# One start offset for every token chunk of the late products' activations

## Chip, cores and metric

One core of one Trainium2 chip. The metric is the device time of one execution in microseconds. The core has a matmul engine (TensorE, PE in the profile; its weight loads are listed as PEld), VectorE (DVE), ScalarE (ACT), GpSimd (POOL), SyncE (SP) and DMA queues. [...]

## The reference, cut to what matters

1088 tokens (1024 of a prompt, 64 of a sample) of width 1024 go through one layer: a token mixer, an output projection, and a gated feed-forward part.

```python
mix = jnp.concatenate([mla_out, ret_out, sb_out], axis=-1) @ p["w_o"][l]
x = x + g1 * mix
h = rmsnorm(x, p["g_norm2"][l]) * (1.0 + sc2) + sh2
up = h @ p["w_up"][l]                      # 1024 -> 2 x 2816
a, b = up[..., :D_FF], up[..., D_FF:]
conv = conv_b + sum(w[j] * a_ext[:, j:j + L] for j in range(3))   # causal, width 3
y = (jax.nn.silu(conv) * b) @ p["w_down"][l]
x = x + g2 * y
```

## The kernel before, in words

Features lie on the 128 partitions and tokens along the free dimension. The 1088 tokens are cut into three chunks, `CHUNKS = [(0, 364), (364, 726), (726, 1088)]`: 364, 362 and 362 columns. A product moves one chunk of activations past a stationary 128x128 tile of weights and sums in one PSUM bank.

Every fp32 product is made of three. Weights and activations are each split into a high part, rounded to the type float32r, and a low part that holds the rest (also float32r); high by high, low by high and high by low are summed. So for each 128 rows of the contraction TensorE loads three stationary tiles (`wt_hi`, `wt_lo`, `wt_hi`) and moves three blocks of columns (`a_hi`, `a_hi`, `a_lo`).

The diff touches the late stages, all after the token mixer:

- **Projection.** `project` (L2095) runs 24 blocks, one for each of the 8 output tiles and 3 chunks. A block is 8 contraction tiles times 3 thirds, 24 matmuls in a row into one bank, all of them on the same chunk. The activations are `a_hi` and `a_lo` (named act_hi and act_lo in the profile), 8 rows of 1088 columns in each partition, written from `mix_raw` by ACT (high, L1209) and DVE (low, L1646).
- **Second norm.** ACT (`h_high`, L934) and DVE (`h_low`, L1422) write the normed activations into the same `a_hi` and `a_lo`.
- **Feed-forward.** 22 tiles of 128 hidden features. `up` (L2131) makes six blocks of 24 matmuls for each tile through `project`: three chunks of the branch a, then three of the branch b (the first tile goes chunk by chunk). Between them stand the parts of `down` (L2155) for the tile before: six parts of 12 matmuls, a part being four (output tile, chunk) pairs of three matmuls each, in the order of `divmod(q, 3)`, so that the chunk changes after every three matmuls. In the last tile alone the order is chunk by chunk. `down` moves `u_hi` and `u_lo`, two slots of 1088 columns, which ACT (`u_high`, L1261) and DVE (`u_low`, L1709) write from `u_val`.

Tiles 2 to 19 run in a loop of two tiles. The order on each engine is written out by hand, with semaphores between engines. SP loads the weight tiles into `wt_raw` three deep; ACT and DVE split them into the six slots of `wt_parts`. DVE adds each product of `down` to the residual (L1718) and frees its bank.

Buffers are laid end to end in SBUF. Those of the late stages all begin 32 bytes beyond a multiple of 64 (`a_hi`, for one, at byte 115,296 of each partition), and a row of 1088 fp32 columns is 4352 bytes, 68 times 64. So in `a_hi`, `a_lo`, `u_hi` and `u_lo` chunk 0 begins 32 bytes beyond a multiple of 64, chunk 1 (1456 bytes on) 16 bytes, and chunk 2 (2904 bytes on) 56 bytes.

```python
last = pe.matmul(out[:, :b - a], ww[:, slot, P * k:P * k + P], aa[:, k, a:b],
                 start=(k == 0 and m == 0), stop=(k == KT - 1 and m == 2))
```

Of the kernel before, what the change touches and what calls it, by code (L numbers as in the profile page):

```python
# [14 lines left out]
F32 = mybir.dt.float32  # L15
F32R = mybir.dt.float32r
ALU = mybir.AluOpType
ACT = mybir.ActivationFunctionType
AX = mybir.AxisListType.X

P = 128
D = 1024
KT = D // P
LP, LS = 1024, 64
T = LP + LS
# [2 lines left out]
ROWS = [P] * 8 + [LS]  # L28
CHUNKS = [(0, 364), (364, 726), (726, 1088)]
CW = 364  # L30
H_MLA, NOPE, ROPE, HV = 8, 64, 32, 64
QD = NOPE + ROPE
QR, KVR = 384, 256
# [6 lines left out]
NF = FF // P  # L40
# [20 lines left out]
def segments(c):  # L61

    return split_run(*CHUNKS[c])


def split_run(a, b):
    return [(a, b, 0)] if b <= LP else [(a, LP, 0), (LP, b, 1)]


def chunk_of(t, runs=CHUNKS):  # L70
# [68 lines left out]
KINDS = [("S", 0), ("M", 0), ("M", 1), ("S", 1), ("M", 2), ("M", 3), ("S", 2), ("M", 4), ("M", 5), ("S", 3),  # L139
         ("M", 6), ("M", 7)]  # L140
UNITS = [(n, kind, h) for n in range(NTILE) for kind, h in KINDS]
FF_SPARE = KT * T - (4 * T + 2 * (T + 4) + T + 2 + 2 * CW + 8 + 4 * NF + 9)
T_LAG = {"M": 2, "S": 5}
EARLY_SPLIT = 103
MIX_STEP = 17
# [10 lines left out]
def down_order(f, q):  # L156

    return (q % KT, q // KT) if isinstance(f, int) and f == NF - 1 else divmod(q, 3)
# [116 lines left out]
def build(nc, I, O, stop_after=None):  # L275
# [4 lines left out]
    with ctx:  # L280
        def sem(name):
            return ctx.enter_context(nc.semaphore(name))

        def sbuf(scope):
            return lambda name, shape, dt=F32: scope.enter_context(nc.sbuf_tensor(name, [P, *shape], dt))
# [3 lines left out]
        bank = [psum[:, i, :] for i in range(8)]  # L289
# [15 lines left out]
        rb = s1("rb", [T])  # L305
        sq_hn = s1("sq_hn", [5 * CW])
        sums_x = s1("sums_x", [NTILE])
# [96 lines left out]
        s4 = sbuf(late)  # L404

        mix_scope = ExitStack()
        mix_raw = sbuf(mix_scope)("mix_raw", [KT, T])
        mix_scope.close()
        u_hi = s4("u_hi", [2, T], F32R)
        u_lo = s4("u_lo", [2, T], F32R)  # L410
        a_ext = s4("a_ext", [2, T + 4])
        conv = s4("conv", [T + 2])
        u_val = s4("u_val", [2, CW])
        f_vec = s4("f_vec", [2, 4])
        conv_out = s4("conv_out", [4, NF])
        fin = s4("final_stats", [FIN_SLOTS, 3])
        spare = s4("spare", [FF_SPARE])
        wt_raw = s4("wt_raw", [RAW_SLOTS, KT * P])
        wt_parts = s4("wt_parts", [WT_SLOTS, 2, KT * P], F32R)
        wt_hi, wt_lo = wt_parts[:, :, 0, :], wt_parts[:, :, 1, :]  # L420
        a_hi = s4("act_hi", [KT, T], F32R)
        a_lo = s4("act_lo", [KT, T], F32R)
        res = s4("residual", [KT, T])
        late.close()

# [1 line left out]
        diag = sq_hn[:, D:D + 3 * P].rearrange("p (a n) -> p a n", a=3)  # L427
        norm_bufs = [dict(x=xT, hi=h_hi, lo=h_lo, rb=rb, hn=sq_hn[:, 0:3 * CW].rearrange("p (a n) -> p a n", a=3)),
                     dict(x=res, hi=a_hi, lo=a_lo, rb=conv,
                          sq=a_ext[:, 0, 0:2 * CW].rearrange("p (a n) -> p a n", a=2),  # L430
                          hn=a_ext[:, 1, 0:3 * CW].rearrange("p (a n) -> p a n", a=3))]
        g_fin = conv[:, 0:D]
# [94 lines left out]
        s_mhi = sem("mix_hi_written")  # L527
        s_mlo = sem("mix_lo_written")
# [13 lines left out]
        s_uh = sem("u_hi_written")  # L542
# [357 lines left out]
        def _(act):  # L900
# [27 lines left out]
            def h_high(n, c):  # L928
                for k in range(KT):
                    j = NH[n] + 8 * c + k  # L930
                    act.wait_ge(s_hn, j + 1)
                    base = NORM_RUNS[n][c][0]
                    for a, b, which in split_run(*NORM_RUNS[n][c]):
                        last = act.activation(norm_bufs[n]["hi"][:, k, a:b],  # L934
                                              norm_bufs[n]["hn"][:, (8 * c + k) % 3, a - base:b - base],
                                              ACT.Identity, bias=mod[:, 24 * n + k, which:which + 1])
                    last.then_inc(s_hhi, 1)
# [74 lines left out]

            h_high(0, 0)
            h_high(0, 1)
            copy_z(0)
            h_high(0, 2)
            copy_z(1)
            copy_z(2)
# [187 lines left out]
            pieces_done(act, ORDER[-1])  # L1206
            for c, k, n in MIX_SPLITS:
                lo, hi = CHUNKS[c]
                act.activation(a_hi[:, k:k + n, lo:hi], mix_raw[:, k:k + n, lo:hi], ACT.Copy).then_inc(s_mhi, 1)  # L1209
            for idx in range(3, 6):  # L1210
                split_hi(1, idx % 3, idx, first=True)
            for j, (d, c) in enumerate(PROJ):
# [43 lines left out]
            def u_high(f, slot, c, first=False):  # L1256
                act.wait_ge(s_u, 3 * f + c + 1)
                if not first and c == 0:
                    act.wait_ge(s_dn, 24 * (f - 1))
                a, b = CHUNKS[c]  # L1260
                act.activation(u_hi[:, slot, a:b], u_val[:, c % 2, :b - a], ACT.Copy).then_inc(s_uh, 1)  # L1261

            def ffn_tile(f, slot, tiles, first=False, early=False):

# [37 lines left out]
        def _(dve):  # L1302
# [112 lines left out]
            def h_low(n, c, k):  # L1415
                bufs = norm_bufs[n]
                j = NH[n] + 8 * c + k
                dve.wait_ge(s_hn, j + 1)
                dve.wait_ge(s_hhi, j + 1)
                base = NORM_RUNS[n][c][0]  # L1420
                for a, b, which in split_run(*NORM_RUNS[n][c]):
                    last = dve.scalar_tensor_tensor(out=bufs["lo"][:, k, a:b],  # L1422
                                                    in0=bufs["hn"][:, (8 * c + k) % 3, a - base:b - base],
                                                    scalar=mod[:, 24 * n + k, which:which + 1],
                                                    in1=bufs["hi"][:, k, a:b].bitcast(F32), op0=ALU.add, op1=ALU.subtract)
                last.then_inc(s_h, 1)

            def norm(n, chunks):
# [45 lines left out]
            for k in range(3):  # L1474
                last = dve.tensor_scalar(w_uq[:, k, :], w_uq[:, k, :], vec_a[:, 80 + k:81 + k], None, ALU.mult)
# [167 lines left out]
            for i, (c, k, n) in enumerate(MIX_SPLITS):  # L1643
                lo, hi = CHUNKS[c]
                dve.wait_ge(s_mhi, i + 1)
                dve.tensor_tensor(a_lo[:, k:k + n, lo:hi], mix_raw[:, k:k + n, lo:hi],  # L1646
                                  a_hi[:, k:k + n, lo:hi].bitcast(F32), ALU.subtract).then_inc(s_mlo, 1)
            for idx in range(3, 6):
                split_lo(1, idx % 3, idx)
            dve.wait_ge(s_res, 16)  # L1650
            for j, (d, c) in enumerate(PROJ):
                dve.wait_ge(s_y, j + 1)
                for a, b, which in segments(c):
                    last = dve.scalar_tensor_tensor(
                        out=res[:, d, a:b], in0=bank[j % 5][:, a - CHUNKS[c][0]:b - CHUNKS[c][0]],
                        scalar=mod[:, 16 + d, which:which + 1], in1=res[:, d, a:b], op0=ALU.mult, op1=ALU.add)
# [49 lines left out]
            def u_low(f, slot, c):  # L1706
                a, b = CHUNKS[c]
                dve.wait_ge(s_uh, 3 * f + c + 1)
                dve.tensor_tensor(u_lo[:, slot, a:b], u_val[:, c % 2, :b - a], u_hi[:, slot, a:b].bitcast(F32),  # L1709
                                  ALU.subtract).then_inc(s_ul, 1)  # L1710

            def add_down(f, n):
# [61 lines left out]
        def _(pe):  # L1774
# [106 lines left out]
            for j in range(4):  # L1881
                for k in range(2):
                    last = pe.transpose(bank[k][:, P * j:P * j + P], c_lat[:, j, P * k:P * k + P], ident[:])
            last.then_inc(s_cT, 1)
            for j in range(4):
                for k in range(2):
                    last = pe.transpose(bank[2 + k][:, P * j:P * j + P], c_sk[:, j, P * k:P * k + P], ident[:])
            last.then_inc(s_cT, 1)
            for j in range(4):
                last = pe.transpose(bank[4][0:32, P * j:P * j + P], c_kr[:, j, :], ident[:])  # L1890
# [204 lines left out]
            def project(out, c, slot, first=False):  # L2095

                a, b = CHUNKS[c]
                for k in range(KT):
                    if first:
                        pe.wait_ge(s_mlo, 1 + next(i for i, (x, y, n) in enumerate(MIX_SPLITS) if x == c and y <= k < y + n))  # L2100
                    for m, (ww, aa) in enumerate(thirds):
                        last = pe.matmul(out[:, :b - a], ww[:, slot, P * k:P * k + P], aa[:, k, a:b],  # L2102
                                         start=(k == 0 and m == 0), stop=(k == KT - 1 and m == 2))
                return last

# [49 lines left out]
            def down(f, slot, ring, tile_no, n):  # L2155

                if n == 0:
                    pe.wait_ge(s_wlow, tile_no + 1)
                    pe.wait_ge(s_ul, 3 * f + 3)
                for q in range(4 * n, 4 * n + 4):  # L2160
                    d, c = down_order(f, q)
                    a, b = CHUNKS[c]
                    if not (isinstance(f, int) and f == 0 and q < 4):
                        pe.wait_ge(s_dr, 24 * f + q - 3)
                    for m, (ww, uu) in enumerate(((wt_hi, u_hi), (wt_lo, u_hi), (wt_hi, u_lo))):
                        last = pe.matmul(bank[4 + q % 4][:, :b - a], ww[:, ring, P * d:P * d + P], uu[:, slot, a:b],  # L2166
                                         start=(m == 0), stop=(m == 2))
                    last.then_inc(s_dn, 1)

# [50 lines left out]
```

## Time and profile before

| what | us |
|---|---|
| median of 3 runs | 1747.95 |
| the three runs | 1735.06, 1747.95, 1748.23 |
| profiled execution, its own time | 1738.63 |
| its span, first to last instruction | 1736.7 |
| granted TensorE clock, mean over the span | 0.970 |

The span leaves 1.9 us of the profiled execution's time around it. The profiled execution is one run; it lies 9.3 us below the median of the three. In the rows below a matmul's own length overlaps the next one's; the time it costs is the distance from its start to the next start, called its pitch here. Where the timeline joins two matmuls of the same names into one row (x2), the next row of the same kind starts three matmuls later.

### The profile page before, as it was taken

Reading aid. Unit: us, or ns where it says so; the run is one execution under the profiler, and the core shown is the slowest. Engines: PE = TensorE matmul, PEld = TensorE weight load, DVE = VectorE, ACT = ScalarE, POOL = GpSimd, SP = SyncE. Lnnn points to the kernel's source line nnn. Section 1 sums busy time; section 2 is a strip of 40 time slices with the busy share of each in tenths; the row PEclk is TensorE's granted clock in tenths of the full one; section 3 lists DMA queues with packets and bytes.
Section 4 is the critical chain, followed back from the end, with each engine's and each line's share of the span. In section 5 each row is a group of like instructions: output and inputs, shape, how many; then the busy total and the mean of one; then the engine's idle time right before and its main releaser. Section 6 shows DMA issues by size and latency. Waiting matters only on the chain.

```text
span 1736.7 us, 27549 instructions
## 1 busy us (share of the span) xinstructions
PE 1661.3 (96%) x10050; PEld 1497.0 (86%) x10050; DVE 1063.3 (61%) x2316; ACT 609.0 (35%) x1199; POOL 169.8 (10%) x226
## 2 busy tenths in 40 slices
PE   6899999899899999999998999999999999999996
PEld 3599999646676777777997999999999999999996
DVE  3766555346776676666327666665666666566657
ACT  4621000235666666666225222121212222121213
POOL 0011111212322212111210000000000000000000
PEclk8999999879988999999999999999999999999999
DMA  9545555511211110016210211111111211111003
GB/s 329 192 157 154 170 157 160 183 39 36 66 48 48 48 36 17 13 49 219 86 37 16 70 37 49 37 43 53 36 48 36 60 36 48 36 36 60 12 1 116
DMA packets 114221, 133.61 MB, mean 77 GB/s; under 512 B 14954, under 2 KB 91545, under 8 KB 112793
## 3 DMA queue, kind: packets, MB, share of 16 engines
q1 hardware_dynamic: 110809, 121.76, 22.0%
q0 software_dynamic: 3328, 10.73, 1.7%
q8 instruction: 53, 0.87, 0.2%
q14 instruction: 31, 0.25, 0.0%
HBM read 107.47 MB, written 27.23 MB: 78 GB/s over the span
## 4 chain that ended last, share of the span: by engine, by line
PE 86%; DVE 5%; ACT 5%; issue 3%; DMA 1%; SPq 0%; ACTq 0%; DVEq 0%; POOLq 0%
PE psum L2102 34%; PE psum L2166 15%; PE psum L1868 13%; PE psum L2071 6%; PE psum L2022 3%; PE psum L2051 3%; PE psum L2026 2%; PE psum L1954 2%; PE psum L1896 1%; PE psum L1901 1%; PE psum L1934 1%; PE psum L1782 1%; DVE h_lo L1422 1%; ACT pT L1163 1%; PE psum L1804 1%
## 5 line engine op out<-in xcount | busy, mean ns | idle before, releaser
L2102 PE MATMUL psum<-act_hi,wt_parts 128*128 128x362 f32 (+1 forms) x2496 | 614.4, 328 | 9.4 <-DVE act_lo L1422 5.2
L1718 DVE SCALAR_TENSOR_TENSOR residual<-psum,mod,residual 128x364 f32<-128x364 f32 (+2 forms) x704 | 299.7, 494 | 257.7 <-PE psum L2166 257.6
L2102 PEld LDWEIGHTS psum<-act_hi,wt_parts 128*128 128x128 f32 x2496 | 441.4, 189 | 12.1 <-issue 6.8
L2102 PE MATMUL psum<-act_lo,wt_parts 128*128 128x362 f32 (+1 forms) x1248 | 408.3, 327 | 0.0
L2166 PE MATMUL psum<-u_hi,wt_parts 128*128 128x362 f32 (+1 forms) x1056 | 263.3, 330 | 3.0 <-issue 3.0
L2102 PEld LDWEIGHTS psum<-act_lo,wt_parts 128*128 128x128 f32 x1248 | 235.0, 188 | 0.0
L2166 PEld LDWEIGHTS psum<-u_hi,wt_parts 128*128 128x128 f32 x1056 | 188.1, 189 | 3.3 <-issue 3.3
L1868 PE MATMUL psum<-w_hi,h_hi 128*128 128x308 f32 (+1 forms) x576 | 177.3, 308 | 3.9 <-DVE h_lo L1422 2.1
L1868 PE MATMUL psum<-w_lo,h_hi 128*128 128x308 f32 (+1 forms) x576 | 175.9, 305 | 0.0
L1868 PE MATMUL psum<-w_hi,h_lo 128*128 128x308 f32 (+1 forms) x576 | 175.4, 304 | 0.0
L2166 PE MATMUL psum<-u_lo,wt_parts 128*128 128x364 f32 (+1 forms) x528 | 174.6, 331 | 0.0
L1261 ACT ACTIVATE u_hi<-u_val 128x362 fp32r<-128x362 f32 (+1 forms) x66 | 33.4, 507 | 291.0 <-DVE u_val L1701 291.0
L1868 PEld LDWEIGHTS psum<-w_hi,h_hi 128*128 128x128 f32 (+1 forms) x576 | 105.7, 183 | 6.6 <-DVE h_lo L1422 2.6
L1240 ACT ACTIVATE a_ext<-psum 128x364 f32<-128x364 f32 (+1 forms) x88 | 32.1, 392 | 224.8 <-PE psum L2102 224.8
L2071 PEld LDWEIGHTS psum<-v_mla,pT 128*128 128x128 f32 (+1 forms) x656 | 80.8, 190 | 31.6 <-issue 20.2
L1868 PEld LDWEIGHTS psum<-w_lo,h_hi 128*128 128x128 f32 (+1 forms) x576 | 105.6, 183 | 0.4
L1868 PEld LDWEIGHTS psum<-w_hi,h_lo 128*128 128x128 f32 (+1 forms) x576 | 105.5, 183 | 0.4
L1163 ACT ACTIVATE pT<-psum 128x512 f32<-128x512 f32 (+3 forms) x156 | 69.6, 476 | 102.6 <-PE psum L2051 102.4
L1620 DVE TENSOR_TENSOR wt_parts<-wt_raw,wt_parts 128x1024 fp32r<-128x1024 f32 x74 | 91.0, 1232 | 22.0 <-ACT wt_parts L1184 22.0
L2166 PEld LDWEIGHTS psum<-u_lo,wt_parts 128*128 128x128 f32 x528 | 100.3, 190 | 0.0
L2071 PE MATMUL psum<-v_mla,pT 128*128 128x64 f32 (+1 forms) x656 | 82.4, 271 | 12.1 <-ACT pT L1163 9.8
L2022 PE MATMUL psum<-kT,qT 96*128 96x512 f32 (+4 forms) x224 | 87.7, 504 | 1.2 <-DVE zsb L1587 1.2
(227 smaller groups left out, 2172.4 us busy)
## 6 DMA issues: line engine op xcount, KB each, us to landing
wt_raw<-in_w_up SPq DMA_DIRECT2D x44, 512.0 KB, 3.8
ada_raw<-in_w_ada SPq DMA_DIRECT2D x32, 512.0 KB, 3.8
wt_raw<-in_w_down SPq DMA_DIRECT2D x22, 512.0 KB, 4.3
w_raw<-in_w_in SPq DMA_DIRECT2D x16, 616.0 KB, 5.6
z_scratch<-z_out POOLq DMA_DIRECT2D x64, 154.0 KB, 2.9
z_in<-z_scratch SPq DMA_DIRECT2D x8, 1232.0 KB, 5.3
ada_first<-in_w_ada SPq DMA_DIRECT2D x16, 512.0 KB, 11.5
xT_scratch<-xT SPq DMA_DIRECT2D x1, 4352.0 KB, 19.0
```

The source lines that it names most:

```text
L1163: last = act.activation(pT[:, wn % 4, :len(blocks), :r], src[:, :len(blocks), :r], ACT.Copy)\
L1261: act.activation(u_hi[:, slot, a:b], u_val[:, c % 2, :b - a], ACT.Copy).then_inc(s_uh, 1)
L1620: dve.tensor_tensor(wt_lo[:, slot], wt_raw[:, raw], wt_hi[:, slot].bitcast(F32), ALU.subtract)\
L1718: last = dve.scalar_tensor_tensor(out=res[:, d, a:b], in0=bank[4 + q % 4][:, a - CHUNKS[c][0]:b - CHUNKS[c][0]], scalar=mod[:, 40 + d, whi ...
L1868: last = pe.matmul(bank[t % 3][:r, 0:ZG], hh[:, k, P * t:P * t + r], ww[:, slot, k, :], start=(k == 0 and m == 0), stop=(k == KT - 1 and m ...
L1954: last = pe.matmul(b7[:r, 0:384], qnT[:, k, :r], w_uq[:, k, 384 * (s - 2):384 * (s - 1)], start=(k == 0), stop=(k == 2))
L2022: last = pe.matmul(out, qT[:QD, slot, h, :r], kT[:QD, h, first + a:first + b], start=True, stop=True)
L2026: last = pe.matmul(out, sqT[lo:lo + 64, slot, h // 2, :r], skT[lo:lo + 64, h // 2, first + a:first + b], start=True, stop=True)
L2051: last = pe.transpose(out[:size, P * k:P * k + r], src[:, col - first:col - first + size], ident[:r, :r])
L2071: last = pe.matmul(bank[pv_bank(v)][:r, 64 * (v % 8):64 * (v % 8) + 64], pT[:size, W_NO[x] % 4, k % 4, :r], vals, start=(k == 0), stop=(k ...
L2102: last = pe.matmul(out[:, :b - a], ww[:, slot, P * k:P * k + P], aa[:, k, a:b], start=(k == 0 and m == 0), stop=(k == KT - 1 and m == 2))
L2166: last = pe.matmul(bank[4 + q % 4][:, :b - a], ww[:, ring, P * d:P * d + P], uu[:, slot, a:b], start=(m == 0), stop=(m == 2))
```

## The change

The three chunks of `a_hi`, `a_lo`, `u_hi` and `u_lo` are laid 368 columns (1472 bytes, 23 times 64) apart in place of 364 and 362, and the whole buffer starts its first chunk 6 columns (24 bytes) in. With the 32 bytes of the buffer's own start, each chunk of each row begins 56 bytes beyond a multiple of 64. A row now has 1104 columns, 4416 bytes or 69 times 64. The widths of the chunks stay 364, 362 and 362. Everything that writes or reads these four buffers goes through `col`. The buffers after `u_lo` move up by 384 bytes, which the shorter `spare` takes back; `a_lo` moves by 576 and the residual by 1152 bytes. All of these are multiples of 64. No instruction, wait or transfer is added, removed or put elsewhere in an order. The first norm, whose buffers are others, keeps its columns (`if n else a`).

```diff
...
+LINE, LINE_AT = 368, 6
...
+def col(c, a):
+    return a - CHUNKS[c][0] + LINE * c
...
-FF_SPARE = KT * T - (4 * T + 2 * (T + 4) + T + 2 + 2 * CW + 8 + 4 * NF + 9)
+FF_SPARE = KT * T - (2 * (6 * LINE + 16) + 2 * (T + 4) + T + 2 + 2 * CW + 8 + 4 * NF + 9)
...
-        u_hi = s4("u_hi", [2, T], F32R)
-        u_lo = s4("u_lo", [2, T], F32R)
+        def lined(name, rows):
+            whole = s4(name, [rows * 3 * LINE + 16], F32R)
+            return whole[:, LINE_AT:LINE_AT + rows * 3 * LINE].rearrange("p (a n) -> p a n", a=rows)
+        u_hi = lined("u_hi", 2)
+        u_lo = lined("u_lo", 2)
...
-        a_hi = s4("act_hi", [KT, T], F32R)
-        a_lo = s4("act_lo", [KT, T], F32R)
+        a_hi = lined("act_hi", KT)
+        a_lo = lined("act_lo", KT)
...
-                        last = act.activation(norm_bufs[n]["hi"][:, k, a:b],
+                        at = col(c, a) if n else a
+                        last = act.activation(norm_bufs[n]["hi"][:, k, at:at + b - a],
...
-                act.activation(a_hi[:, k:k + n, lo:hi], mix_raw[:, k:k + n, lo:hi], ACT.Copy).then_inc(s_mhi, 1)
+                act.activation(a_hi[:, k:k + n, col(c, lo):col(c, hi)], mix_raw[:, k:k + n, lo:hi], ACT.Copy).then_inc(s_mhi, 1)
...
-                act.activation(u_hi[:, slot, a:b], u_val[:, c % 2, :b - a], ACT.Copy).then_inc(s_uh, 1)
+                act.activation(u_hi[:, slot, col(c, a):col(c, b)], u_val[:, c % 2, :b - a], ACT.Copy).then_inc(s_uh, 1)
...
-                    last = dve.scalar_tensor_tensor(out=bufs["lo"][:, k, a:b],
+                    at = col(c, a) if n else a
+                    last = dve.scalar_tensor_tensor(out=bufs["lo"][:, k, at:at + b - a],
-                                                    in1=bufs["hi"][:, k, a:b].bitcast(F32), op0=ALU.add, op1=ALU.subtract)
+                                                    in1=bufs["hi"][:, k, at:at + b - a].bitcast(F32), op0=ALU.add, op1=ALU.subtract)
...
-                dve.tensor_tensor(a_lo[:, k:k + n, lo:hi], mix_raw[:, k:k + n, lo:hi],
-                                  a_hi[:, k:k + n, lo:hi].bitcast(F32), ALU.subtract).then_inc(s_mlo, 1)
+                dve.tensor_tensor(a_lo[:, k:k + n, col(c, lo):col(c, hi)], mix_raw[:, k:k + n, lo:hi],
+                                  a_hi[:, k:k + n, col(c, lo):col(c, hi)].bitcast(F32), ALU.subtract).then_inc(s_mlo, 1)
...
-                dve.tensor_tensor(u_lo[:, slot, a:b], u_val[:, c % 2, :b - a], u_hi[:, slot, a:b].bitcast(F32),
+                dve.tensor_tensor(u_lo[:, slot, col(c, a):col(c, b)], u_val[:, c % 2, :b - a],
+                                  u_hi[:, slot, col(c, a):col(c, b)].bitcast(F32),
...
-                        last = pe.matmul(out[:, :b - a], ww[:, slot, P * k:P * k + P], aa[:, k, a:b],
+                        last = pe.matmul(out[:, :b - a], ww[:, slot, P * k:P * k + P], aa[:, k, col(c, a):col(c, b)],
...
-                        last = pe.matmul(bank[4 + q % 4][:, :b - a], ww[:, ring, P * d:P * d + P], uu[:, slot, a:b],
+                        last = pe.matmul(bank[4 + q % 4][:, :b - a], ww[:, ring, P * d:P * d + P],
+                                         uu[:, slot, col(c, a):col(c, b)],
```

## Rows read from the trace of the kernel before

**Rows 1.** The page: span, TensorE's busy time, chain by engine.
```profile
span 1736.7 us, 27549 instructions
...
PE 1661.3 (96%) x10050; PEld 1497.0 (86%) x10050; DVE 1063.3 (61%) x2316; ACT 609.0 (35%) x1199; POOL 169.8 (10%) x226
...
PE 86%; DVE 5%; ACT 5%; issue 3%; DMA 1%; SPq 0%; ACTq 0%; DVEq 0%; POOLq 0%
```

**Rows 2.** Windows: each engine's busy time in three stages.
```profile
core 0: us, PE busy (x) PEld busy (x) DVE busy (x) ACT busy (x) POOL busy (x), PEclk, DMA share, GB/s
...
820.00:918.00 98.00, 96.47 (x572) 94.50 (x570) 38.96 (x62) 29.76 (x48) 14.58 (x15) 1.00 0.23 77
918.00:990.00 72.00, 66.13 (x384) 65.13 (x385) 50.55 (x117) 31.21 (x55) 0.00 (x0) 0.98 0.12 38
990.00:1697.00 707.00, 707.00 (x4287) 707.00 (x4286) 444.64 (x947) 159.10 (x236) 0.00 (x0) 1.00 0.13 40
```

**Rows 3.** Groups by line, 995 to 1690 us: busy, mean | idle before.
```profile
L2102 PE MATMUL psum<-act_hi,wt_parts 128*128 128x362 f32 (+1 forms) x1874 | 458.0, 326 | 0.0
...
L1718 DVE SCALAR_TENSOR_TENSOR residual<-psum,mod,residual 128x362 f32<-128x362 f32 (+1 forms) x624 | 265.8, 494 | 239.0 <-PE psum L2166 239.0
```

**Rows 4.** Chain of waits from 1004 us: start, length, what, count.
```profile
1004.70 4.00 PE psum L2102 x24
1008.69 2.01 PE psum L2166 x12
1010.70 3.96 PE psum L2102 x24
1014.66 2.01 PE psum L2166 x12
1016.67 3.85 PE psum L2102 x24
1020.51 2.00 PE psum L2166 x12
```

**Rows 5.** Timeline of TensorE in three blocks of chunk 2 in the projection.
```profile
826.08 0.48 PE L2102 MATMUL psum<-act_hi,wt_parts 128*128 128x362 f32 x2
...
826.56 0.48 PE L2102 MATMUL psum<-act_hi,wt_parts 128*128 128x362 f32 x2
...
838.44 0.50 PE L2102 MATMUL psum<-act_hi,wt_parts 128*128 128x362 f32 x2
...
838.94 0.33 PE L2102 MATMUL psum<-act_hi,wt_parts 128*128 128x362 f32 x1
...
909.68 0.49 PE L2102 MATMUL psum<-act_hi,wt_parts 128*128 128x362 f32 x2
...
910.17 0.49 PE L2102 MATMUL psum<-act_hi,wt_parts 128*128 128x362 f32 x2
```

**Rows 6.** Chain of waits, projection: its first 19 blocks in one piece.
```profile
816.61 75.84 PE psum L2102 x456
```

**Rows 7.** Timeline of TensorE in the last down product: chunk 1, then chunk 2.
```profile
1709.76 0.49 PE L2166 MATMUL psum<-u_hi,wt_parts 128*128 128x362 f32 x2
...
1710.76 0.49 PE L2166 MATMUL psum<-u_hi,wt_parts 128*128 128x362 f32 x2
...
1712.77 0.50 PE L2166 MATMUL psum<-u_hi,wt_parts 128*128 128x362 f32 x2
...
1713.78 0.33 PE L2166 MATMUL psum<-u_hi,wt_parts 128*128 128x362 f32 x1
```

**Rows 8.** Groups by line and shape, whole span: the splits of u.
```profile
L1709 DVE TENSOR_TENSOR u_lo<-u_val,u_hi 128x362 fp32r<-128x362 f32 x44 | 23.4, 532 | 12.6 <-ACT u_hi L1261 12.6
...
L1261 ACT ACTIVATE u_hi<-u_val 128x362 fp32r<-128x362 f32 x44 | 22.3, 507 | 235.7 <-DVE u_val L1701 235.7
...
L1709 DVE TENSOR_TENSOR u_lo<-u_val,u_hi 128x364 fp32r<-128x364 f32 x22 | 11.6, 528 | 0.1
...
L1261 ACT ACTIVATE u_hi<-u_val 128x364 fp32r<-128x364 f32 x22 | 11.2, 508 | 55.3 <-DVE u_val L1701 55.3
```

## Prediction

> **What bounds the kernel now.** I read the page first, then the stages, then the chain. TensorE is busy for 1661.3 of the 1736.7 us of the span, and the chain that ended last lies on it for 86% [rows 1]. The four buffers of the diff are used in three stages: the projection (98 us, TensorE busy for 96.47), the second norm with the first feed-forward tile (72 us, 66.13) and the other feed-forward tiles (707 us, all of them busy, at a granted clock of 1.00, the 2.4 GHz level) [rows 2]. In the last of these no matmul waits for anything: idle before the products of `up` is 0.0 us, while DVE stands still for 239.0 us waiting for the matmuls of `down` [rows 3], and over that stage DVE is busy for 444.64 and ACT for 159.10 of 707 us [rows 2]. So what decides there is the pitch of the matmuls and nothing else: how far one start lies from the next.
>
> That pitch is not the same for the three chunks. The chain shows a feed-forward tile's blocks one after another [rows 4]. A block of 24 matmuls takes 4.00 us on chunk 0, 3.96 us on chunk 1 and 3.85 us on chunk 2, that is 167, 165 and 160 ns for one. Chunks 1 and 2 have the same 362 columns, the same clock and the same weights' layout; what differs is where the block begins, 16 bytes beyond a multiple of 64 or 56. The change puts all three where chunk 2 is. A part of `down` (12 matmuls, chunks mixed) takes 2.00 to 2.01 us, 167 ns each, whichever chunk.
>
> The offset alone doesn't set the pitch, though, and the rows show this too. In the projection chunk 2, at the same 56 bytes, has run at three paces: three matmuls in 0.48 us (826.08 to 826.56), in 0.50 us (838.44 to 838.94) and in 0.49 us (909.68 to 910.17), so 160, 167 and 163 ns [rows 5]. And in the last `down` product, which alone stays on one chunk, six matmuls of chunk 1 take 1.00 us and six of chunk 2 take 1.01 us: 167 and 168 ns [rows 7]. A block keeps the pace with which it is entered; 56 bytes is the only start at which the trace shows 160, but not a promise of it.
>
> **The change part by part.** No instruction, wait or transfer comes or goes, so no queue is passed and nothing is put late by a wait. What can change is the duration of what reads and writes the four buffers.
>
> *Products of `up`, chunk 1.* 22 tiles with two blocks each make 44 blocks. It becomes what chunk 2 is, 362 columns at 56 bytes. At 3.85 in place of 3.96: 44 x 0.11 = 4.8 us less. Bounds: 44 x (4.00 - 3.96) = 1.8 us more at the 167 ns pace, 4.8 less at the 160 one. I take 4.8 less, because the many blocks of chunk 2 in the loop run so.
>
> *Products of `up`, chunk 0.* 44 blocks. No row shows 364 columns at 56 bytes. Bounds: 0 if the two columns more keep it at 4.00, 44 x 0.15 = 6.6 us less if it comes to 3.85. I take 6.6, since chunk 2 with nearly the same length is the nearest row.
>
> *Products of `up`, chunk 2.* Nothing moves in its rows but what runs before them. Bounds: 0, or 44 x 0.15 = 6.6 us more if it is now entered so that it falls to the 167 ns pace. I take 0.
>
> *Projection.* Its first 19 blocks take 75.84 us, 3.99 each [rows 6]; there are 24. If all came to 3.85: 24 x 0.14 = 3.4 us less; if all stay near 167 ns: 0. Chunk 2 ran there at each of three paces [rows 5], so I take half, 1.7 less.
>
> *Products of `down`.* 22 x 6 = 132 parts at 2.005 us. At 160 ns a part would take 1.92: 132 x 0.085 = 11.2 us less. At the 168 ns that chunk 2 shows when `down` stays on it [rows 7], 2.02: 132 x 0.015 = 2.0 us more. The second is the nearer row, as it is `down` itself with one offset throughout; the first is only a pace of another product. I take 0 and keep both ends.
>
> *Writers.* The splits of u take the same time at whichever start: on ACT 507 ns for chunks 1 and 2 (16 and 56 bytes) and 508 for chunk 0 (32 bytes), on DVE 532 and 528 [rows 8]. Even 20 ns more on each of DVE's 66 low splits would be 1.3 us beside 239.0 us in which DVE waits for TensorE [rows 3]: nothing. If TensorE gains 2% of the 707 us, DVE goes from 63% busy to 64%, so that no engine takes its place. In the norm, where DVE and ACT are on the chain, the writes are of the same kind; I cost them at 0.
>
> Sum: 4.8 + 6.6 + 1.7 = 13.1 us less. Against the profiled execution's 1738.63 that is 1725.5. The median of the runs lies 9.3 us above that execution, at 1747.95, and I can't see from one trace why. One block kind at the slower pace costs 44 x 0.15 = 6.6 us, so that most of the 9.3 may be the pace itself, which the change would put right; the other 2.7 us I leave in. That gives 1728 us.
>
> [...]
>
> **The rivals.**
>
> *Down gains too (1714).* If the pace of 160 ns needs a stream without changes of offset, `down` gets it as well, now that all its chunks have the same start: 11.2 us more off, 1725.5 - 11.2 = 1714. Against it stands the last `down` product [rows 7].
>
> *364 columns hold chunk 0 back (1734).* If the length and not the start keeps chunk 0 at 4.00, 6.6 us of the gain is gone and the projection's share of it, and 1738.6 - 4.8 = 1734 is left. For it: chunk 0 is the slowest, and is the one with the two columns more. Nothing in the trace parts length from start there.
>
> *The start does nothing (1739 to 1748).* The 160 ns of chunk 2 would be a pace that came from the order around it, the same 56 bytes giving 167 elsewhere [rows 5]. Then the change doesn't do what it says, and the time stays between the profiled execution's and the median.
>
> *Slower (1755).* The loop is entered differently, and all blocks lock to the pace that chunk 2 shows in the last `down`, 168.3 ns or 4.04 for a block. Then chunk 0 gives 0.04, chunk 1 0.08 and chunk 2 0.19 us more in each of 44 rounds, 13.6 us; the projection 24 x 0.05 = 1.2 and `down` 2.0: 1738.6 + 16.8 = 1755. It decides as soon as chunk 2 in the loop loses its 3.85, for then there is nothing on the other side but chunk 1's 0.11.
>
> [...]
>
> **How the numbers follow.** Chances: the forecast 0.36, `down` too 0.15, chunk 0 held back 0.19, nothing 0.14, slower 0.16. The range runs from 1712, just under the case in which `down` gains too, to 1750, just over the end of the case in which nothing happens; left out is most of the last rival, 0.16, and what little the first may have beyond its 1714. A change of 1%, which is about what a measurement of this kernel can tell from none (its three runs lie 0.8% apart), is 17.5 us against the median: below 1730.5 is faster. `Down` gives 0.15 to that, the forecast 0.31 of its 0.36, chunk 0 held back 0.03: 0.49. Slower means above 1765, which only the last rival on top of the 9.3 us comes near: 0.04. The rest, 0.47, is the same.
>
> **What would show it.** In the chain after, blocks of 24 in the loop: 3.85 on all three chunks if I am right; 4.00, 3.85, 3.85 if length holds chunk 0; 4.0 on chunk 2 if it has lost its pace. Parts of `down` at 2.00, or 1.92 in the first rival. The round of three blocks and three parts, 17.83 us now (the six lengths of [rows 4] added), should be 17.57. I am wrong if chunk 2 doesn't keep its pace, or if the pace hangs on the step from one start to the next and not on the start itself.

## The result and the profile after

The changed kernel takes 1743.21 us (median of 12 runs, 1736.0 to 1747.23), the kernel before 1735.12 us (median of 12 runs, 1730.92 to 1748.23). The ratio on record is 1.0038, with a 95% interval of 1.0020 to 1.0057: slower by 0.4% (the two medians by themselves are 8.1 us, 0.5%, apart), where I had forecast 1728 and a gain. The first three runs of before, with a median of 1747.95, were not typical of it: of 23 later runs of it only three took about 1748 us, with a mean granted clock of 0.963 or 0.964 where the other twenty had 0.971 to 0.976.

The page of the changed kernel, the same three lines as in [rows 1]:

```profile
span 1740.6 us, 27549 instructions
...
PE 1664.6 (96%) x10050; PEld 1499.3 (86%) x10050; DVE 1062.7 (61%) x2316; ACT 608.6 (35%) x1199; POOL 169.6 (10%) x226
...
PE 86%; ACT 5%; DVE 5%; issue 3%; DMA 1%; SPq 0%; ACTq 0%; DVEq 0%; POOLq 0%
```

The span is 3.9 us longer and TensorE 3.3 us busier. The shape is as it was: the share of the chain on TensorE has not moved. Next the window of the feed-forward loop, and the groups by line in it (to be held against [rows 2] and [rows 3]):

```profile
core 0: us, PE busy (x) PEld busy (x) DVE busy (x) ACT busy (x) POOL busy (x), PEclk, DMA share, GB/s
...
985.00:1703.00 718.00, 718.00 (x4321) 718.00 (x4320) 447.61 (x957) 160.40 (x237) 0.00 (x0) 1.00 0.13 40
```

```profile
L2115 PE MATMUL psum<-act_hi,wt_parts 128*128 128x362 f32 (+1 forms) x1872 | 461.2, 327 | 0.0
...
L1731 DVE SCALAR_TENSOR_TENSOR residual<-psum,mod,residual 128x364 f32<-128x364 f32 (+1 forms) x624 | 265.3, 493 | 244.0 <-PE psum L2179 244.0
```

Still no idle time before the matmuls of `up` (0.0), and DVE waits for `down` 244.0 us, a little more than before: no other engine took the place of the bound. The pitch of the matmuls themselves got longer. The chain of waits shows where (compare [rows 4]; L2115 is `project`, L2179 `down`; the blocks shown are chunk 1, 2, 0, 1, 2, 0):

```profile
1009.23 3.95 PE psum L2115 x24
1013.18 2.02 PE psum L2179 x12
1015.20 3.97 PE psum L2115 x24
1019.17 2.01 PE psum L2179 x12
1021.18 4.05 PE psum L2115 x24
1025.23 2.01 PE psum L2179 x12
1027.24 3.94 PE psum L2115 x24
...
1033.18 3.94 PE psum L2115 x24
...
1039.11 4.04 PE psum L2115 x24
```

A block of chunk 0 takes 4.04 to 4.05 us (4.00 before), one of chunk 1 3.94 to 3.95 (3.96) and one of chunk 2 3.94 to 3.97 (3.85). The parts of `down` are where they were, 2.01 and 2.02 in these rows. From the first block of tile 2 to that of tile 21, nineteen tiles, the trace has 677.2 us before and 682.4 after. Added block by block, chunk 2 gives 4.4 us of these 5.3 and chunk 0 gives 1.7; chunk 1 takes back 0.6 and `down` 0.3. The stages ahead of the projection, which the change doesn't touch, were 2.1 us shorter in this execution (the projection starts at 814.51 in place of 816.61), which is why the span shows less. The medians differ by 2.8 us more than the loop does, and what makes that up I haven't found.

The first 19 blocks of the projection, against [rows 6], and the splits of u, against [rows 8], didn't move:

```profile
814.51 75.91 PE psum L2115 x456
```

```profile
L1721 DVE TENSOR_TENSOR u_lo<-u_val,u_hi 128x362 fp32r<-128x362 f32 x44 | 23.4, 531 | 12.6 <-ACT u_hi L1272 12.6
...
L1272 ACT ACTIVATE u_hi<-u_val 128x362 fp32r<-128x362 f32 x44 | 22.3, 507 | 238.6 <-DVE u_val L1713 238.6
```

Inside a block there is something new. The timeline of a chunk 0 block, one row for each row of the contraction (three matmuls from start to start):

```profile
1021.02 0.50 PE L2115 MATMUL psum<-act_hi,wt_parts 128*128 128x364 f32 x2
...
1021.53 0.49 PE L2115 MATMUL psum<-act_hi,wt_parts 128*128 128x364 f32 x2
...
1022.02 0.49 PE L2115 MATMUL psum<-act_hi,wt_parts 128*128 128x364 f32 x2
...
1022.52 0.51 PE L2115 MATMUL psum<-act_hi,wt_parts 128*128 128x364 f32 x2
...
1023.04 0.51 PE L2115 MATMUL psum<-act_hi,wt_parts 128*128 128x364 f32 x2
```

The steps are 0.51, 0.49, 0.50 and 0.52 us, and the next, 0.51 again, starts the same walk over for the second half of the block. In the kernel before, all the rows of a block in the loop but its first had the same step to within 0.01. A row of the changed kernel is 4416 bytes long, 64 more than a multiple of 256, so that the blocks of chunk 0 in act_hi begin in turn 120, 184, 248 and 56 bytes beyond a multiple of 256; the old row of 4352 was 17 x 256, and chunk 2 always began at 184. That pointed to the first theory, called A below: what counts is the place of a block within 256 bytes.

### The profile page after: what moved, and what is told of

It is laid out like the page before. It is cut to its first block, busy times and chain, and to the rows that moved or that the text cites. A ratio compares the mean times of both kernels' runs of the same rounds, so it can differ in the third digit from the quotient of the medians.

```text
span 1740.6 us, 27549 instructions
## 1 busy us (share of the span) xinstructions
PE 1664.6 (96%) x10050; PEld 1499.3 (86%) x10050; DVE 1062.7 (61%) x2316; ACT 608.6 (35%) x1199; POOL 169.6 (10%) x226
## 4 chain that ended last, share of the span: by engine, by line
PE 86%; ACT 5%; DVE 5%; issue 3%; DMA 1%; SPq 0%; ACTq 0%; DVEq 0%; POOLq 0%
PE psum L2115 34%; PE psum L2179 15%; PE psum L1881 13%; PE psum L2084 6%; PE psum L2035 3%; PE psum L2064 3%; PE psum L2039 2%; PE psum L1967 2%; PE psum L1909 1%; PE psum L1914 1%; PE psum L1795 1%; PE psum L1947 1%; DVE h_lo L1434 1%; ACT pT L1174 1%; PE psum L1817 1%
## 5 line engine op out<-in xcount | busy, mean ns | idle before, releaser
L2115 PE MATMUL psum<-act_hi,wt_parts 128*128 128x362 f32 (+1 forms) x2496 | 618.3, 329 | 9.3 <-DVE act_lo L1434 5.1
L2115 PEld LDWEIGHTS psum<-act_hi,wt_parts 128*128 128x128 f32 x2496 | 443.6, 188 | 12.0 <-issue 6.8
L2115 PE MATMUL psum<-act_lo,wt_parts 128*128 128x362 f32 (+1 forms) x1248 | 410.8, 329 | 0.0
L2179 PE MATMUL psum<-u_hi,wt_parts 128*128 128x362 f32 (+1 forms) x1056 | 263.4, 331 | 3.1 <-issue 3.1
L2115 PEld LDWEIGHTS psum<-act_lo,wt_parts 128*128 128x128 f32 x1248 | 235.4, 189 | 0.0
L2179 PEld LDWEIGHTS psum<-u_hi,wt_parts 128*128 128x128 f32 x1056 | 188.5, 189 | 3.3 <-issue 3.3
L2179 PE MATMUL psum<-u_lo,wt_parts 128*128 128x364 f32 (+1 forms) x528 | 174.0, 330 | 0.0
L2179 PEld LDWEIGHTS psum<-u_lo,wt_parts 128*128 128x128 f32 x528 | 100.2, 190 | 0.0
```

## The experiments

All take the pace of the blocks from the profile; the whole time of one execution wanders too much for that (the stages ahead of the projection alone end between 809 and 819 us in these runs). "Place" below is the start of a block in bytes beyond a multiple of 256; the weight tiles of the late stages stand at place 96 except where said. The kernels after the changed one give act and u their own constants (`A_` and `U_`: row length, lead, and the columns at which the chunks begin). The diffs below show these constants alone; a `-` line gives the values of the kernel that the run starts from.

| kernel | chunk 0 | chunk 1 | chunk 2 | 19 tiles, us | execution, us |
|---|---|---|---|---|---|
| before | 4.00 | 3.96 | 3.85 | 677.2 | 1738.63 |
| changed | 4.04 to 4.05 | 3.94 to 3.95 | 3.94 to 3.97 | 682.4 | 1742.26 |
| 1: act rows 18 x 256, all at 184 | 4.00 | 3.93 to 3.94 | 3.92 to 3.93 | 678.9 | 1734.63 |
| 2: before, weights and act 64 on | 4.00 | 3.96 | 3.85 | 676.7 | 1733.58 |
| 3: before, act alone 64 on | 3.96 | 3.99 | 3.95 | 681.0 | 1743.70 |
| 4: before, act rows 69 x 64 alone | 4.01 | 3.99 | 3.98 | 684.0 | 1744.10 |
| 5: as 1, widths 362, 362, 364 | 3.92 to 3.93 | 3.92 and 4.00 | 4.00 to 4.01 | 679.2 | 1736.84 |
| 6: as 1, u as before | 4.00 | 3.93 | 3.85 | 674.9 | 1734.13 |
| 7: as 1, u rows 18 x 256, all at 208 | 4.00 | 3.93 | 4.00 | 681.5 | 1745.34 |
| 8: before, weights and act 32 on | 3.99 to 4.00 | 3.97 | 4.01 | 682.7 | 1749.20 |
| 9: as 6, timed | 4.00 | 3.93 | 3.85 | 674.9 | 1732.27 |
| 10: as 6, chunk 0 at 160 | 3.96 | 3.93 | 3.85 | 674.6 | 1732.67 |
| 11: before, the change's u alone | 4.00 | 3.95 to 3.96 | 3.92 to 3.93 | 679.3 | 1738.12 |
| 12: changed, blocks at 32 beyond 64 | 4.01 to 4.02 | 3.97 to 3.99 | 3.97 to 3.98 | 682.5 | 1746.05 |

The columns are the lengths of the blocks of 24 matmuls in tiles 2 to 21 (one odd block in runs 5 and 6 left out), the time from the first block of tile 2 to that of tile 21, and the whole profiled execution. One execution of each was profiled, and run 9 is a second one of run 6's kernel. The kernel before, run once beside runs 1 to 4, took 1735.05, and beside runs 5 to 8 1734.36.

**Run 1: the rows made a multiple of 256.**

```diff
-A_ROW, A_LEAD, A_AT = 1104, 6, (0, 368, 736)
+A_ROW, A_LEAD, A_AT = 1152, 22, (0, 384, 768)
```

> The changed kernel, but the chunks of act_hi and act_lo lie 384 columns apart (1536 bytes, 6 x 256) in rows of 1152 (18 x 256), so that every block of the projection and of up begins 184 bytes beyond a multiple of 256, where chunk 2 of the kernel before began. Down is left as the change has it. Theory A (what counts is the place within 256 bytes; the change's rows of 69 x 64 bytes walk through four places): up blocks of chunks 1 and 2 take 3.85 us in the loop, chunk 0 between 3.85 and 4.00; the profiled execution 10 to 15 us below the changed kernel's 1742, so 1727 to 1732. Theory B (the 160 ns of chunk 2 came from how its blocks were entered, after other starts): chunk 2 stays at 3.94 to 3.97 and the time at 1740 to 1745.

Its chain, one half round (chunks 0, 1, 2 and 0 again):

```profile
1036.11 4.00 PE psum L2121 x24
...
1042.12 3.93 PE psum L2121 x24
...
1048.04 3.92 PE psum L2121 x24
...
1053.96 4.00 PE psum L2121 x24
```

The walk is gone and 17.85 us for the half round stand against 17.93 of the changed kernel (1021.18 to 1039.11), so that the layout of act cost something (row length and starts both changed here; run 4 parts them); but chunk 2 came back to 3.92 only, not to 3.85, at the very place where it had 3.85 in the kernel before, and the execution, 1734.63, missed the 1727 to 1732 expected. Theory A alone doesn't do. Chunk 0, now at that place too, stayed at 4.00.

**Run 4: the row length alone.**

```diff
-a_hi = s4("act_hi", [KT, T], F32R)
+a_hi = s4("act_hi", [KT, T + 16], F32R)[:, :, 0:T]     # a_lo likewise, behind a gap that keeps its place
```

> The kernel before with one part of the change alone: rows of act_hi and act_lo 4416 bytes long (69 x 64) in place of 4352 (17 x 256), chunks left at 32, 16 and 56 bytes. Theory A: chunk 2's blocks walk through four places within 256 bytes and take 3.93 to 3.97 us in place of 3.85, some 4 to 5 us more over its 44 blocks, with a pattern of pitches that comes round after 12 matmuls (4 rows of 3). Theory B: chunk 2 keeps 3.85 and 160 ns throughout, as only the row pitch differs.

```profile
1037.26 4.01 PE psum L2103 x24
...
1043.28 3.99 PE psum L2103 x24
...
1049.28 3.99 PE psum L2103 x24
```

Chunk 2 goes from 3.85 to 3.98 and 3.99, and the nineteen tiles from 677.2 to 684.0. The chunks' own starts within a row were not touched. So this part of the change is enough by itself to take away what chunk 2 had. The steps of the eight rows of its block, 0.485, 0.504, 0.506, 0.497, 0.487, 0.504, 0.506 and 0.497 us on average, come round after four rows, as theory A said, but the loss is larger than the 4 to 5 us it gave. It is also larger than that of the whole change, 682.4, so that the parts of the change don't simply add up.

**Runs 2 and 3: whose place it is.**

```diff
-... + 8 + 4 * NF + 9)            # FF_SPARE, the buffer ahead of the weights
+... + 8 + 4 * NF + 9) + 16       # run 2: weights, act, residual 64 bytes on
+gap = s4("gap", [16])            # run 3: between the weights and a_hi; act, residual 64 bytes on
```

> The kernel before with weights and activations both 64 bytes further on (the u buffers stay). Theory A in its plain form (place of the moving block within 256 bytes alone): chunk 2 now begins 248 beyond a multiple of 256 and loses its 3.85 us a block, to 3.92 to 4.00; chunks 0 and 1 change too. Theory A2 (place relative to the weights' place): the up blocks keep 4.00, 3.96 and 3.85 us, and only down changes. Theory B: nothing changes.

> The kernel before with act_hi and act_lo 64 bytes further on and the weights where they were. Theories A and A2 both: chunk 2 (248 beyond a multiple of 256) takes 3.92 to 4.00 us a block in place of 3.85; the paces equal those of the run with both moved under A and differ from them under A2. Theory B: 4.00, 3.96 and 3.85 as before.

The half rounds of run 2 and of run 3 (chunks 0, 1, 2):

```profile
1035.73 4.00 PE psum L2102 x24
...
1041.73 3.96 PE psum L2102 x24
...
1047.69 3.85 PE psum L2102 x24
```

```profile
1041.75 3.96 PE psum L2103 x24
...
1047.72 3.99 PE psum L2103 x24
...
1053.72 3.95 PE psum L2103 x24
```

Run 2 has the three lengths of the kernel before, run 3 three others, although the act blocks stand at the same places in both. What the two differ in is the distance between moving block and weight tile; as u stayed, that of u to the weights differs too. The projection settles it, for no `down` runs there and u isn't read: its blocks 13 to 18, from start to start, take on average 3.994, 3.965 and 4.001 us on chunks 0, 1 and 2 in the kernel before, the same to 1 ns in run 2, and 3.961, 3.999 and 3.966 in run 3. Chunk 0 bears that out in the loop: at place 160 it takes 4.00 in run 2 (weights at 160) and 3.96 in runs 3 and 10 (weights at 96). Theory A2 (place relative to the weights) holds as far as these go. Run 8, below, shows that the distance isn't all.

**Run 5: is it the two columns more?**

```diff
-CHUNKS = [(0, 364), (364, 726), (726, 1088)]
+CHUNKS = [(0, 362), (362, 724), (724, 1088)]
```

> The run with act rows of 18 x 256 bytes (every block 184 beyond a multiple of 256), with the chunk widths changed from 364, 362, 362 to 362, 362, 364. Theory L (the two columns more cost a whole step: 364 columns need 167 ns and 362 can do with less): chunk 0's blocks fall from 4.00 to 3.92 or less and chunk 2's rise to 4.00. Rival (chunk 0 is slow for where it stands in the order, after the last part of down): chunk 0 stays at 4.00 with 362 columns.

```profile
1035.80 3.93 PE psum L2121 x24
...
1041.72 4.00 PE psum L2121 x24
...
1047.71 4.00 PE psum L2121 x24
```

Chunk 0 with 362 columns falls to 3.93 and chunk 2 with 364 takes 4.00. At this place it is the length that holds chunk 0 at 4.00, not where it stands in the order. Since `down` has the new widths too, the projection is again the cleaner case: blocks 13 to 18 take 4.008, 3.932 and 3.920 us on chunks 0, 1 and 2 in run 1, and 3.932, 3.920 and 4.008 here. In the loop chunk 1, with 362 columns as before, takes 4.00 in every odd tile and 3.92 in every even one, at one and the same place. What alternates with the tiles is the slot of u that `down` reads between the blocks, and in rows of 69 x 64 bytes the two slots stand at different places.

**Runs 6, 7 and 11: what runs ahead of the block.** The same act layout as run 1 with two other layouts of u, and the act layout of before with the change's u:

```diff
-U_ROW, U_LEAD, U_AT = 1104, 6, (0, 368, 736)
+U_ROW, U_LEAD, U_AT = 1088, 0, (0, 364, 726)      # run 6, u as before
+U_ROW, U_LEAD, U_AT = 1152, 44, (0, 384, 768)     # run 7
```

> act rows of 18 x 256 bytes with every block at 184, but u_hi and u_lo as in the kernel before (chunks at 32, 208 and 120 beyond a multiple of 256), so that the parts of down ahead of each up block are those of before. Theory E (a block keeps a pace set by how it is entered): chunk 2 is entered from a down part on chunk 1 as before and takes 3.85 us again, in place of 3.92 and 3.93. Rival (place alone, without memory): 3.92 to 3.93 as with the other u.

> As the run with act rows of 18 x 256, and the u buffers too in rows of 18 x 256 with each chunk at 208, 112 bytes beyond the weights' place, where the last down product's chunk 1 ran at 160 ns in two of the four runs so far and at 167 before. If one fixed place lets down settle at 160 ns: its parts take 1.93 to 1.96 in place of 2.00 and the 20 tiles of the loop 8 us less, the profiled execution 1722 to 1728. If the state is left as it falls: parts at 1.98 to 2.02, execution 1732 to 1737.

> The kernel before with the change's u layout alone (368 columns apart, rows of 69 x 64 bytes), act as before. Theory E (pace set by entry): up blocks, whose own places are untouched, may change: chunk 2 leaves 3.85 for 3.92 or 4.00. Place alone: up blocks stay at 4.00, 3.96 and 3.85, and only down moves, chunk 0's triples slower and chunk 2's faster as in the changed kernel.

```profile
1036.31 4.00 PE psum L2121 x24
...
1042.29 3.93 PE psum L2121 x24
...
1048.22 3.85 PE psum L2121 x24
```

```profile
1023.26 4.00 PE psum L2121 x24
...
1029.26 3.92 PE psum L2121 x24
...
1035.18 4.00 PE psum L2121 x24
```

```profile
1037.54 4.00 PE psum L2121 x24
...
1043.55 3.96 PE psum L2121 x24
...
1049.52 3.92 PE psum L2121 x24
```

Chunk 2, always 362 columns at place 184 with the weights at 96, takes 3.85 in run 6, 4.00 in run 7 and 3.92 in runs 1 and 11; between runs 1, 6 and 7, and between run 11 and the kernel before (3.85), only u is different. The buffers behind u, which other engines use, move along with it, but in the projection, without `down`, that does nothing: blocks 13 to 18 take 4.008, 3.932 and 3.920 us in runs 1, 6 and 7 alike (to 1 ns), and run 11 has the lengths of the kernel before. So u's layout reaches these blocks through `down`. Theory E (a block keeps a pace set by how it is entered) is confirmed: the place allows several steady paces (160, 163.5 and 167 ns for a matmul), and what ran ahead decides which one a block gets. Run 11 also says that the second part of the change, the layout of u, is enough by itself to cost chunk 2 its 3.85. Of run 7's hope for `down` nothing came: its parts stayed at 2.00 and 2.01, and the execution, 1745.34, lay above both outcomes expected.

The plainest case is a product that no edit touched. In run 6 the u buffers and the weights stand where they do in the kernel before, and the last `down` product on chunk 1 runs so:

```profile
1705.20 0.48 PE L2185 MATMUL psum<-u_hi,wt_parts 128*128 128x362 f32 x2
...
1706.16 0.48 PE L2185 MATMUL psum<-u_hi,wt_parts 128*128 128x362 f32 x2
```

Six matmuls in 0.96 us, 160 ns each. In the kernel before the same product took 1.00 for six [rows 7], and in run 9, which is the kernel of run 6 once more, it ran at 167 ns again:

```profile
1703.89 0.49 PE L2185 MATMUL psum<-u_hi,wt_parts 128*128 128x362 f32 x2
...
1704.89 0.49 PE L2185 MATMUL psum<-u_hi,wt_parts 128*128 128x362 f32 x2
```

What ran ahead was not quite the same in these executions. After a wait of 3.04 to 3.05 us the matmuls on chunk 0 that lead into this product ran at a granted clock of 0.50, and it came back to 1.00 before chunk 0 was done, at other matmuls in the kernel before than in runs 6 and 9, and at other points within one triple in these two (1702.07 to 1702.77 in run 6, 0.70 us for the three; 0.67 in run 9).

**Run 8: 32 bytes.** Edit as in run 2 with `+ 8`.

> The kernel before with weights and act buffers 32 bytes further on, so that a weight tile begins on a multiple of 64, and act blocks keep their distance from it; u stays, so its distance changes by 32. If only the distance counts: up blocks 4.00, 3.96 and 3.85. If the weight tile's own start counts (512 bytes from a multiple of 64 touch 8 pieces of 64, from 32 beyond it 9): all paces change, the blocks of chunks 0 and 1 to 3.85 to 3.95, the execution to 1722 to 1730.

Neither outcome: chunk 0 and 1 about as before, chunk 2 at 4.01. The distance of act to the weights is the old one, that of u has changed. Its entry from `down` can't be the whole reason: in the projection, where u plays no part, chunk 2's first block takes 4.008 here and 3.845 in the kernel before, and blocks 13 to 18 take 3.995, 3.951 and 4.007 against 3.994, 3.965 and 4.001. So at one distance the start itself counts for something; how much of it in the loop I can't part.

**Run 12: is 56 worth anything?**

```diff
-A_ROW, A_LEAD, A_AT = 1104, 6, (0, 368, 736)     # U_ likewise
+A_ROW, A_LEAD, A_AT = 1104, 0, (0, 368, 736)
```

> The changed kernel without the 24 bytes of lead, so that every block begins 32 bytes beyond a multiple of 64 in place of 56, rows still 69 x 64 bytes. If the 56 bytes are worth something by themselves (the premise of my forecast): every block of chunks 1 and 2 slower than the changed kernel's 3.94 to 3.97, towards 4.00, and the execution 2 to 6 us longer. If only the walk through the places counts: 3.93 to 4.05 again and the execution within 3 us of the changed kernel's.

The nineteen tiles take 682.5 us, the changed kernel's 682.4: chunks 1 and 2 are slower by up to 0.04 us a block, as the first outcome has it, and chunk 0 is faster by about 0.03, which makes up for them. The execution is 3.8 us longer, which that outcome has too, but none of it lies in these tiles. So the 24 bytes of lead, which put the 56 into the change, moved the sum over the loop by nothing.

**Runs 9 and 10: the version to keep.** Run 9 is run 6, timed; run 10 has `A_LEAD, A_AT = 16, (0, 390, 774)`.

> act rows of 18 x 256 bytes with every block at 184, u as in the kernel before, the same kernel as in the sixth run, now timed against the kernel before. Its loop of tiles was 2.2 us shorter (674.9 against 677.2) and chunk 2 kept 3.85. If the states of entry are the same in every execution: 2 us below the kernel before, ratio 0.997 to 1.000. If they are drawn anew each time: no difference.

> As the ninth, but chunk 0 begins at 160 beyond a multiple of 256 (64 beyond the weights' place), where in the third run its blocks of 364 columns took 3.96 us; chunks 1 and 2 at 184. If place decides for chunk 0: 3.96 in place of 4.00, 1.8 us less in the loop than the ninth, 673. If what stands ahead of it decides too: any of 3.96 to 4.00, and chunk 2 may lose its 3.85.

Run 10, chunks 0, 1 and 2:

```profile
1037.03 3.96 PE psum L2121 x24
...
1042.99 3.93 PE psum L2121 x24
...
1048.93 3.85 PE psum L2121 x24
```

Run 9: 1732.35 us (12 runs) against 1736.36 (23 runs of the kernel before on that chip), ratio 0.9976 with an interval of 0.9961 to 0.9992. That is 0.2% below the kernel before; the changed one, 0.4% above it, was not timed beside it. Chunk 2 had its 3.85 in both executions profiled. Run 10: 1732.02 us, 0.9975 (0.9952 to 0.9998). Its chunk 0 came to 3.96 as expected, but the loop is only 0.2 us shorter than run 9's, since `down` is slower by nearly as much: on chunks 0, 1 and 2 its matmuls take 167.2, 166.7 and 168.0 ns in place of 166.7, 165.8 and 166.6 (mean pitch in tiles 1 to 20). One part gives back what another gets.

## Why the prediction was wrong

**What held.** TensorE's pitch bounds the feed-forward tiles, no wait moved and no engine took over: as said. The writers cost nothing, as said. `Down` as a whole stayed where it was, as I had taken it.

**The step that failed is the term of chunk 2, "Nothing moves in its rows but what runs before them", taken at 0.** It measured 3.85 to 3.94 and 3.97, 44 x 0.105 = 4.6 us more by the mean of the two, most of the loss. Something did move in its rows: their length went from 17 x 256 bytes to 69 x 64, and run 4 shows that this alone takes chunk 2 to 3.98. And what runs before them, which the sentence names and then prices at nothing, counts: run 11 shows 3.92 with the new u alone. I had written the bound of 6.6 us more beside the term and had the three paces of chunk 2 in the projection [rows 5], but I read a place as 56 beyond 64, when the rows of before could only say that a start 184 beyond 256, 88 beyond the weights' place, and entered in one way, gave 160 ns.

**Chunk 1**, -4.8 forecast: 3.96 to 3.945, 44 x 0.015 = 0.7 us less. It walks through four places, and even with the walk taken out (run 1) it gets the 163.5 ns pace, 3.93, and not 160.

**Chunk 0**, -6.6 forecast: 4.00 to 4.045, 2.0 us more. The rival that 364 columns hold it back was right (runs 1 and 5: 4.00 at chunk 2's place), and the walk put 0.045 on top. One place that is better for it exists, 3.96 in runs 3 and 10.

**Projection**, -1.7 forecast: 75.84 to 75.91 for the first 19 blocks, nothing.

The three terms give 4.6 + 2.0 - 0.7 = 5.9 us more over 44 blocks of each, by rounded lengths; 5.3 were measured over nineteen of the 22 tiles.

**The level.** I put the 9.3 us between the three runs' median and the profiled execution down partly to the pace and added 2.7 us. Over 12 runs the kernel before has 1735.12, so there was no such gap to explain, and the lower granted clock of the later runs near 1748, 0.963 or 0.964 against 0.971 to 0.976, points to the clock and not to the pace. That the measured 1743.21 lies between the ends I gave is luck: the upper one came from this level.

Of the rivals, the "slower" one had half of the mechanism, a loop that is entered differently (run 11), and the right point from which it decides, chunk 2 losing its 3.85; its price of 168 ns for all blocks was too high, and the row length (run 4) stands in none of them. What "The start does nothing" says of the 56 bytes is what run 12 shows for the sum of the loop.

What stays open: why a place and an entry give one of the paces and not another. The runs show that distance to the weights and what ran ahead both matter. They don't show the mechanism, nor whether 256 is the number of bytes that counts: runs 1 and 6, with rows of 18 x 256, still have blocks whose rows alternate between 0.488 and 0.492 us. And the same kernel can run an unchanged product at either 160 or 167 ns (runs 6 and 9).

## What to carry to other kernels

Before the fastest of several blocks is taken for a pattern, list everything in which it differs, row length and neighbours included, and look for the same address at another pace in the same trace: here [rows 5] had it. A pad that aligns the start of a block also changes the length of its rows, and with that the places of all rows after the first: here rows of 69 x 64 bytes gave steps from 0.485 to 0.506 us within one block (run 4), where rows of 17 x 256 had given 0.480 from the second row on (before). When matmuls run back to back, judge a change of layout over the whole loop, since a product can lose what another has gained without one instruction of its own being touched (run 10: chunk 0 at 3.96 in place of 4.00 us, `down` up to 1.4 ns a matmul slower, the loop 0.2 us shorter).

## What the runs showed of the hardware

Every record of TensorE's granted clock in the traces is 1.00 or 0.50. The traces give it as a share of the full clock and never in GHz: the frequency that the prediction sets beside 1.00 stands in none of them, and no term of its sum uses it.

With 362 columns of float32r at a granted clock of 1.00, a start at place 184 and the weights at 96, the steady paces were 160, 163.5 and 167 ns; other places had others in between (0.493 us for three matmuls on chunk 1 in the kernel before). In no kernel here did a block in the loop of tiles run below 160 ns a matmul on average; the shortest block took 3.845 us (before).

At a granted clock of 0.50 the paces didn't show. In the last `down` product three matmuls with 364 columns took 0.91 us at that clock, 303 ns each or 1.2 columns a nanosecond, with u as before (run 6), in rows of 18 x 256 bytes (run 7) and as in the change (run 11):

```profile
1698.43 0.81 PE L2185 MATMUL psum<-u_hi,wt_parts 128*128 128x364 f32 x2
...
1699.34 0.81 PE L2185 MATMUL psum<-u_hi,wt_parts 128*128 128x364 f32 x2
```

These rows are run 6's. If the time for a column went with the granted clock alone, 362 columns would take 151 ns at 1.00, half of 303 ns x 362 / 364: an estimate from these rows, and no block of the loop came down to it.

The pace went with the distance between the moving block and the weight tile: chunk 0 at place 160 took 4.00 us with the weights at 160 (run 2) and 3.96 with the weights at 96 (runs 3 and 10). It did not go with that distance alone: in run 8 act keeps its distance to the weights, and chunk 2's first block in the projection took 4.008 us in place of 3.845. Whether it is the weight loads that cost the time is not shown.
